# A gather that waits for one slot more: five of six places in use in layer 0

## The chip, the cores and the metric

One Trainium2 chip, all 8 cores (cores 0 to 3 on one die, 4 to 7 on the other). Every core runs the same program on its own share of the tokens, and no core waits for another. The metric is the time of one execution in device microseconds (us), taken on the slowest core.

## What is computed

A decoder trunk of two layers over 256 tokens of 1,024 features, in float32. Layer 0 mixes tokens with a state-space scan, layer 1 with windowed attention. After each mixer comes a PEER block, the part that matters here: for every token, 8 heads choose 16 experts each out of 16,384. An expert is one row of `peer_u` and one row of `peer_v`.

```python
def expert_block(args):
    xc, idc, gc = args
    act = jax.nn.gelu(jnp.einsum('td,tkd->tk', xc, u_tab[idc])) * gc
    return jnp.einsum('tk,tkd->td', act, v_tab[idc])
```

So a token needs 128 rows of each table, picked by its own indices: a dot product with the row of `u`, a GELU and a gate, and a weighted sum of the rows of `v`.

## The kernel before

**Shares.** A core puts out 32 tokens. Attention looks back over 128 tokens, so layer 0's PEER is computed on each core for 160 tokens, in five groups of 32 (`SEEN = 5`, groups 0 to 4, called g in the code). Layer 1's PEER is computed for the core's own 32 tokens, as group 5. Cores at the start of the sequence have groups with absent tokens, whose indices lie out of bounds and fetch nothing. The table `PART_OF_CORE` gives core 3 the fifth share (no token absent), core 2 the fourth share (32 of its 128 older tokens absent), core 1 the last (none absent) and core 0 the first (all older tokens absent).

**A slot.** The 32 tokens of a group have 4,096 (token, expert) pairs. They are fetched in 32 slots, s = 0 to 31, of 128 rows: partition p holds one row of a table in which the rows of `u` and `v` stand side by side, so a gather is 128 x 2,048 floats, 1,048,576 bytes. The slots of all groups are numbered n = 32 g + s, from 0 to 191 (`ORDER`, `GATHER_AT`); 160 belong to layer 0.

**The places.** `gathered` has `GATHERS = 6` places in SBUF, of which slot n takes place n % 6. GpSimd (POOL) issues the gathers in the order of n (lines 760 to 769), in a loop of its own that does nothing else. Ahead of the slots s = 0 and 16 it waits for the indices (`s_ids`). Ahead of every gather from n = 6 on it waits for `s_vsum`, the count of the slots that TensorE has summed.

**The two users of a place.** VectorE (DVE), in `dots`, waits for a slot's landing (`s_got`), forms the dot products with the `u` half (line 1476, 1.22 us) and counts `s_dot`. Slots go in pairs (`BATCH = 2`): after the dot of the odd slot ScalarE (ACT) applies the GELU (line 972), and VectorE, in `weigh`, multiplies by the gate and spreads the two weights out (lines 1487, 1489, `s_spread`). TensorE (PE), in `expert_sum`, then adds up the `v` halves of both slots of the pair, eight matmul records to a slot (line 1974), and counts `s_vsum` after each.

**What stands beside it.** VectorE's program has further work written in between the dots, by slot number (`beside`): the routing (top-16, indices, gates) of the next group after every even slot, columns of the conditioning matrix (`late_columns`, line 1133, one 512 KB load of SyncE each), angles, squares and the like. TensorE has the tokens of the next group after slot 29 (`tokens`, line 1957): it waits there for all 32 dots of the group, and the sums of slots 30 and 31 are written behind it. The first dot of the next group waits for those tokens in turn. SyncE (SP) loads the columns and layer 1's weights; the last twelve blocks go into the six places once the last slots of layer 0 are done with them (`load_late`, line 684).

**Layer 1.** Between group 4 and group 5 stands the attention layer, with some 55 us in which no gather is issued; then group 5 runs in the same way as the others.

Of the kernel before, what the change touches and what calls it, by code (L numbers as in the profile page):

```python
# [42 lines left out]
SEEN = 5  # L43
# [13 lines left out]
GATHERS = 6  # L57
# [98 lines left out]
def build(nc, x_t, own_mask_d, c_col_d, c_row_d, b_cond, norms, ident_d, time_d, w_cond0, w_cond, w_in, w_glu, w_out,  # L156
# [3 lines left out]
    with ctx:  # L160
# [3 lines left out]
        def sem(name):  # L164
            return ctx.enter_context(nc.semaphore(name))
# [21 lines left out]
        def area(at, *shape, dt=None):  # L187
            n = 1
            for s in shape:
                n *= s  # L190
            v = big[:, at:at + n]
            if dt is not None:
                v = v.bitcast(dt)
            if len(shape) == 2:
                return v.rearrange("p (a b) -> p a b", a=shape[0])
            if len(shape) == 3:
                return v.rearrange("p (a b c) -> p a b c", a=shape[0], b=shape[1])
            if len(shape) == 4:
                return v.rearrange("p (a b c d) -> p a b c d", a=shape[0], b=shape[1], c=shape[2])
            return v  # L200
# [222 lines left out]
        s_vsum = sem("s_vsum")  # L423
# [145 lines left out]
        def load_place(eng, kind, n):  # L569

            k, use = place_of(kind, n)
            if use:
                before, m = PLACE_USERS[k][use - 1]
                eng.wait_ge(s_rpe if before == "row" else s_cdone, m + 1)
            elif FREE_BY[k]:
                eng.wait_ge(*FREE_BY[k])
            eng.dma_start(PLACES[k], w_cond0[2 * KC + n] if kind == "row" else w_cond[n])\  # L577
                .then_inc(in_place(kind, n)[0], 16)

        def shuffle(eng, half, quads, arrived):  # L580

            eng.wait_ge(s_evac, 4 * half + 4)
            chunks = slice(4 * half, 4 * half + 4)
            for q in quads:
                for g in range(2):
                    for i in range(STEP):
                        to, at = 64 * (q % 2) + 16 * i, 32 * q + 16 * g
                        eng.dma_start(u_steps[to:to + 16, chunks, q // 2, g], uT[at:at + 16, chunks, i]).then_inc(arrived, 16)  # L588
# [136 lines left out]
        @block.gpsimd  # L725
        def _(pool):
            nc.gpsimd.memset(ones[:], 1.0).then_inc(s_ones, 1)
            nc.gpsimd.memset(eps_sb[:, 0:1], TWO_PI / 4).then_inc(s_ones, 1)
            nc.gpsimd.memset(eps_sb[:, 1:2], MAGIC).then_inc(s_ones, 1)
            nc.gpsimd.memset(eps_sb[:, 2:3], 1e-6).then_inc(s_ones, 1)  # L730


            nc.gpsimd.memset(c_pad[:], 0.0).then_inc(s_ones, 1)
            nc.gpsimd.memset(halves[:], 0.0).then_inc(s_ones, 1)
            pool.wait_ge(s_ones, 6)
            nc.gpsimd.memset(halves[0:64, 0:1], 1.0).then_inc(s_ones, 1)
            pool.wait_ge(s_ones, 7)
            nc.gpsimd.memset(halves[64:P, 1:2], 1.0).then_inc(s_ones, 1)
            pool.wait_ge(s_ones, 8)
            nc.gpsimd.memset(decay[:, :, :, 0:1], 0.0).then_inc(s_ones, 1)  # L740
            nc.gpsimd.memset(scan_cols[:, 0:2], 0.0).then_inc(s_zero, 1)
            pool.wait_ge(s_ms, 1)
            nc.gpsimd.memset(area(20480, 2048), 0.0).then_inc(s_zero, 1)
            pool.wait_ge(s_cpe, max(FIRST_SLOTS) + 1)
            for n, k in enumerate(C_SETS):
                if n == 2:
                    pool.wait_ge(s_blast, 2)
                    pool.wait_ge(s_into, KC)
                nc.gpsimd.memset(area(20480 + 2048 * k, 2048), 0.0).then_inc(s_zero, 1)
            shuffle(pool, 0, range(2, QUAD), s_ustep[1])  # L750
            pool.wait_ge(s_plain, SLOTS + 2)
            nc.gpsimd.memset(area(14336, 2048), 0.0).then_inc(s_zero, 1)
            pool.wait_ge(s_plain, KC)
            nc.gpsimd.memset(area(16384, 2048), 0.0).then_inc(s_zero, 1)
            pool.wait_ge(s_ustep[1], HALF_BY_POOL)
            shuffle(pool, 1, range(QUAD), s_ustep[1])
            for n in range(AHEAD, EARLY_COLS):
                load_place(pool, "early", n)

            for n, (g, s) in enumerate(ORDER):  # L760
                if s % TOPK == 0:
                    pool.wait_ge(s_ids, 2 * g + s // TOPK + 1)

                if n >= GATHERS:
                    pool.wait_ge(s_vsum, n - GATHERS + 1)
                nc.gpsimd.indirect_dma_start(  # L766
                    gathered[:, n % GATHERS], None, UV_TAB[g // SEEN],
                    bass.IndirectOffsetOnAxis(ids[:, g % 3, s:s + 1], 0),
                    bounds_check=N_EXPERTS - 1, oob_is_err=False).then_inc(s_got[n % GATHERS], 16)
# [352 lines left out]
        def _(dve):  # L1122
# [34 lines left out]
            def inverse_root(k):  # L1157

                _, root_k, rstd_k = NORM_MEM[k]
                dve.wait_ge(s_std, k + 1)  # L1160
                width = T if k == 0 else KEYS_N
                do(v.reciprocal(rstd_k[:, 0:width], root_k[:, 0:width]))
# [555 lines left out]
        def _(pe):  # L1718
# [242 lines left out]
            def expert_sum(g, meanwhile=None):  # L1961

                if g >= 2:
                    pe.wait_ge(s_ytok, g - 1)

                for s in range(EXPERT_SLOTS):
                    n = GATHER_AT[g, s]
                    k = n % GATHERS
                    pe.wait_ge(s_got[k], 16 * (early_got[k] + n // GATHERS + 1))
                    for b, (first, _) in enumerate(SLOT_BATCHES[g]):  # L1970
                        if s == first:
                            pe.wait_ge(s_spread, BATCHES_BEFORE[g] + b + 1)
                    for q in range(QUAD):
                        done = mm(sums(g)[OWN * q:OWN * q + OWN], spread[:, g % 2, s],  # L1974
                                  gathered[:, k, D + QUARTER * q:D + QUARTER * q + QUARTER],
                                  start=s == 0, stop=s == EXPERT_SLOTS - 1)
                    done.then_inc(s_vsum, 1)
                    if meanwhile is not None:
                        meanwhile(s)
# [345 lines left out]
```

## Time and profile before

| | |
|---|---|
| median of 3 runs | 918.78 us (914.83 to 920.09) |
| the profiled execution's own time | 924.75 us |
| its span on the slowest core, core 3 | 923.0 us |
| spans of the other cores | 800.1 to 884.6 us |
| busy on core 3: PE, DVE, ACT, POOL | 48%, 67%, 17%, 27% |
| HBM read by core 3 | 304.07 MB, 330 GB/s over the span |
| gathers' queue (q0), other loads' queue (q1), share of the 16 engines' span | 67.0%, 28.3% |

The profile comes from one execution. Its rows name engines, source lines and tiles; times on a timeline count from the start of core 3's span. On core 3 the five groups of layer 0 take the stretch from 216 to 761 us, layer 1's the one from 819 to the end. A gather's row on POOL is the time in which its descriptors are written (0.99 us), not the transfer. What a timeline row has in brackets is the idle time of its engine just before it, and what ended it. A row of busy time by stretch holds the stretch, its length, the busy time of PE, PEld, DVE, ACT and POOL with their instructions, the granted TensorE clock as a share, the mean busy share of the 16 DMA engines, and the GB/s that they moved. The dot of a slot starts within 0.1 us of the landing where VectorE stood waiting for it; otherwise it starts when VectorE gets to it.

### The profile page before, as it was taken

What the parts mean: (1) busy time and instruction counts of PE and PEld (TensorE: products, weight loads), DVE (VectorE), ACT (ScalarE), POOL (GpSimd) and SP (SyncE); (2) the same over time, 40 slices, a digit from 0 to 9 for tenths busy, and PEclk for the clock granted to TensorE, in tenths of its full rate; (3) what the DMA queues carried; (4) which work ended last, traced back from release to release, by engine and by line L of the source; (5) the groups of instructions that cost most, each with busy time, mean ns of one, the idle gap of its engine ahead of it and who ended that gap; (6) DMA issues with size and microseconds to landing.
All of it is one profiled execution on the core that took longest, in us unless ns stands there. A gap on an engine that the chain in (4) does not pass through costs nothing.

```text
span 923.0 us, 10992 instructions; the slowest of 8 cores (800.1 to 923.0 us)
## 1 busy us (share of the span) xinstructions
PE 443.1 (48%) x3964; PEld 249.4 (27%) x3964; DVE 615.5 (67%) x1527; ACT 161.4 (17%) x379; POOL 248.7 (27%) x290
## 2 busy tenths in 40 slices
PE   3896889874133244324444353323434444713435
PEld 1384468773011021102111121101221112301113
DVE  7793975578466657675874648766556548897665
ACT  6773212122001010111011010011021003110001
POOL 1258021202132332332332232233322200023331
PEclk9997889988555555555656565555555755665557
DMA  8997989989999999999999999999999989999995
GB/s 272 331 318 195 292 258 318 311 293 324 343 342 333 337 326 347 339 352 376 342 352 356 351 378 369 340 368 360 340 347 355 346 300 335 319 325 332 352 410 229
DMA packets 60181, 304.92 MB, mean 330 GB/s; under 512 B 9440, under 2 KB 10848, under 8 KB 35552
## 3 DMA queue, kind: packets, MB, share of 16 engines
q0 software_dynamic: 33360, 216.29, 67.0%
q1 hardware_dynamic: 26048, 87.23, 28.3%
q10 hardware_dynamic: 720, 0.71, 0.3%
q8 instruction: 31, 0.51, 0.3%
q14 instruction: 22, 0.18, 0.1%
HBM read 304.07 MB, written 0.13 MB: 330 GB/s over the span
## 4 chain that ended last, share of the span: by engine, by line
DMA 50%; PE 22%; DVE 16%; issue 9%; ACT 1%; POOL 1%; SPq 0%; POOLq 0%; DVEq 0%; ACTq 0%
DMA big<-uv_tab,big 44%; PE upper L1974 5%; DVE big L1476 5%; PE lower L1730 3%; PE lower L1822 3%; DMA big<-w_cond 3%; DMA ring<-w_out 2%; PE lower L1786 2%; DVE cond_late L1133 1%; POOL big L766 1%; PE inner L1957 1%; PE upper L1864 1%; DVE big L1489 1%; DMA ring<-w_glu 1%; PE inner L2087 1%
## 5 line engine op out<-in xcount | busy, mean ns | idle before, releaser
L1974 PE MATMUL upper<-big 128*32 128x256 f32 x1536 | 189.1, 607 | 394.6 <-DVE big L1489 394.4
L766 POOL DMA_INDIRECT big<-uv_tab,big x192 | 193.7, 1009 | 527.9 <-PE upper L1974 386.1
L1974 PEld LDWEIGHTS upper<-big 128*32 128x32 f32 x1536 | 62.9, 150 | 506.8 <-issue 505.5
L1476 DVE SCALAR_TENSOR_TENSOR pT_before<-big,inner 128x1024 bf16<-128x1024 f32 x96 | 117.2, 1221 | 105.1 <-DMA big<-uv_tab,big 91.7
L1476 DVE SCALAR_TENSOR_TENSOR big<-big,inner 128x1024 bf16<-128x1024 f32 x96 | 117.2, 1221 | 102.0 <-DMA big<-uv_tab,big 74.0
L972 ACT ACTIVATE act_gelu<-big 128x2 f32<-128x2 f32 (+1 forms) x98 | 19.9, 203 | 537.6 <-DVE big L1476 532.1
L1730 PE MATMUL lower<-big,ring 128*128 128x160 f32 x384 | 59.9, 315 | 9.5 <-ACT big L811 4.8
L1730 PEld LDWEIGHTS lower<-big,ring 128*128 128x128 f32 x384 | 56.3, 201 | 12.7 <-issue 8.0
L1133 DVE SCALAR_TENSOR_TENSOR big<-big,c_row 128x1024 f32<-128x1024 f32 x30 | 35.8, 1219 | 2.2 <-DMA big<-w_cond 2.2
L577 POOL DMA_DIRECT2D big<-w_cond x27 | 14.3, 530 | 78.8 <-DVE big L1133 45.2
L1133 DVE SCALAR_TENSOR_TENSOR cond_late<-cond_late,c_row 128x1024 f32<-128x1024 f32 x27 | 32.6, 1220 | 0.0
L1957 PE MATMUL inner<-ident,big 128*128 128x128 f32 x96 | 19.1, 380 | 17.5 <-DVE big L1476 16.6
L1487 DVE TENSOR_TENSOR act_gelu<-act_gelu,big 128x2 f32<-128x2 f32 (+1 forms) x98 | 15.6, 159 | 16.3 <-ACT act_gelu L972 16.2
L1753 PE MATMUL inner<-big,c_pad 128*32 128x512 f32 x64 | 17.4, 698 | 17.8 <-DMA big<-w_cond 17.8
L1133 DVE SCALAR_TENSOR_TENSOR cring<-cring,c_row 128x1024 f32<-128x1024 f32 x21 | 25.3, 1221 | 0.4 <-DMA cring<-w_cond 0.3
L588 POOL DMA_DIRECT2D big<-big x48 | 24.4, 522 | 4.2 <-ACT big L817 4.2
L1489 DVE TENSOR_TENSOR big<-big,act_gelu 128x64 f32<-128x64 f32 (+1 forms) x98 | 21.9, 224 | 3.4
L1957 PEld LDWEIGHTS inner<-ident,big 128*128 128x128 f32 x96 | 17.7, 284 | 20.9 <-issue 19.9
L1822 PE MATMUL lower<-big,ring 128*128 128x256 f32 x80 | 18.0, 380 | 0.7 <-DVE big L1298 0.7
L1822 PEld LDWEIGHTS lower<-big,ring 128*128 128x128 f32 x80 | 15.0, 190 | 2.9 <-issue 0.9
L1327 DVE TENSOR_TENSOR prod<-inner,big 128x512 f32<-128x512 f32 x8 | 5.5, 688 | 14.1 <-PE inner L1837 14.1
L1383 DVE MAX8 big<-big 128x8 f32<-128x128 f32 (+1 forms) x36 | 10.9, 330 | 5.2 <-ACT big L941 4.6
(345 smaller groups left out, 743.3 us busy)
## 6 DMA issues: line engine op xcount, KB each, us to landing
cring<-w_cond SPq DMA_DIRECT2D x33, 512.0 KB, 9.3
big<-w_cond POOLq DMA_DIRECT2D x27, 512.0 KB, 10.3
cond_late<-w_cond SPq DMA_DIRECT2D x27, 512.0 KB, 9.4
big<-w_cond SPq DMA_DIRECT2D x24, 512.0 KB, 14.7
ring<-w_glu SPq DMA_DIRECT2D x8, 512.0 KB, 7.2
ring<-w_out SPq DMA_DIRECT2D x8, 512.0 KB, 9.7
ring<-peer_wq SPq DMA_DIRECT2D x8, 512.0 KB, 9.7
big<-peer_wq SPq DMA_DIRECT2D x8, 512.0 KB, 8.2
```

Source lines behind the costliest of these rows:

```text
L588: eng.dma_start(u_steps[to:to + 16, chunks, q // 2, g], uT[at:at + 16, chunks, i]).then_inc(arrived, 16)
L766: nc.gpsimd.indirect_dma_start(gathered[:, n % GATHERS], None, UV_TAB[g // SEEN], bass.IndirectOffsetOnAxis(ids[:, g % 3, s:s + 1], 0), bo ...
L972: nc.scalar.activation(act_gelu[:, g % 2, slots], act_sum[:, g % 2, slots], ACT.Gelu_apprx_tanh)\
L1133: v.scalar_tensor_tensor(blk, blk, 1.0, c_row[:], ALU.mult, ALU.mult, accum_out=cond[:, col:col + 1])\
L1476: v.scalar_tensor_tensor(dump[n % 2], gathered[:, k, 0:D], 1.0, h_tok, ALU.mult, ALU.mult, accum_out=act_sum[:, g % 2, s:s + 1]).then_inc( ...
L1489: v.tensor_tensor(spread[:, g % 2, slots], select.unsqueeze(1).broadcast_to([P, end - first, OWN]), act_gelu[:, g % 2, slots].unsqueeze(2) ...
L1730: last = mm(bank[m % 2][:, 0:KEYS_N], block_tile(AT[name] + m)[:, kc], src[:, kc], start=kc == 0, stop=kc == KC - 1)
L1753: last = mm(bank[4 + n][at:at + 32, :], c_pad[:, kc], first_slots[k][:, half * 512:half * 512 + 512], start=kc < 2, stop=kc >= KC - 2)
L1786: last = mm(bank[vec_n % 2][at:at + 32, :], c_pad[:, kc], PLACES[ROW_PLACES[n]][:, half * 512:half * 512 + 512], start=kc < 2, stop=kc >= ...
L1822: last = mm(bank[m % 2][:, 0:T], block_tile(m)[:, kc], h0[:, kc], start=kc == 0, stop=kc == KC - 1)
L1957: last = mm(bank[TOK_BANKS[ch // 4]][:, (ch % 4) * P:(ch % 4) * P + P], sq_part[:, ch], ident[:], start=True, stop=True)
L1974: done = mm(sums(g)[OWN * q:OWN * q + OWN], spread[:, g % 2, s], gathered[:, k, D + QUARTER * q:D + QUARTER * q + QUARTER], start=s == 0, ...
```

## The change

The gather of slot n waited until slots 0 to n - 6 were summed: n - 5 of them, the last of which had held its place. In layer 0 it now waits for one slot more, n - 5. Group 5 keeps the old count. The place that a slot goes into, the order of the gathers and every other wait stay, and so do all tiles and sizes.

```diff
                 if n >= GATHERS:
-                    pool.wait_ge(s_vsum, n - GATHERS + 1)
+                    pool.wait_ge(s_vsum, n - GATHERS + (2 if g < SEEN else 1))
                 nc.gpsimd.indirect_dma_start(
                     gathered[:, n % GATHERS], None, UV_TAB[g // SEEN],
```

No instruction moves on any engine: only the number in the waits of gathers 6 to 159 is another. With slots summed in pairs, this is what a sum lets go, for the pair of slots 2b and 2b + 1:

| sum of | before | now |
|---|---|---|
| slot 2b | gather of 2b + 6 (even) | gather of 2b + 5 (odd) |
| slot 2b + 1 | gather of 2b + 7 (odd) | gather of 2b + 6 (even) |

## Rows read from the trace of the kernel before

**Rows 1.** The page: its first line, and the chain of waits by line.
```profile
span 923.0 us, 10992 instructions; the slowest of 8 cores (800.1 to 923.0 us)
...
DMA big<-uv_tab,big 44%; PE upper L1974 5%; DVE big L1476 5%; PE lower L1730 3%; PE lower L1822 3%; DMA big<-w_cond 3%; DMA ring<-w_out 2%; PE lower L1786 2%; DVE cond_late L1133 1%; POOL big L766 1%; PE inner L1957 1%; PE upper L1864 1%; DVE big L1489 1%; DMA ring<-w_glu 1%; PE inner L2087 1%
```

**Rows 2.** The view of the cores: span and mean granted clock of one.
```profile
core 7: 884.6 us, clock 0.658
```

**Rows 3.** The page's costliest groups: the gathers on POOL.
```profile
L766 POOL DMA_INDIRECT big<-uv_tab,big x192 | 193.7, 1009 | 527.9 <-PE upper L1974 386.1
```

**Rows 4.** Busy time by stretch, core 3; last columns DMA share, GB/s.
```profile
216.00:330.00 114.00, 31.32 (x311) 12.20 (x314) 68.11 (x201) 9.59 (x26) 33.88 (x34) 0.53 0.99 337
330.00:713.00 383.00, 151.52 (x1147) 64.74 (x1140) 249.00 (x646) 45.13 (x105) 117.11 (x117) 0.55 0.99 353
```

**Rows 5.** The same view, core 2.
```profile
216.00:330.00 114.00, 31.78 (x312) 11.86 (x310) 68.92 (x201) 10.36 (x25) 34.47 (x35) 0.52 0.99 337
330.00:713.00 383.00, 167.88 (x1274) 71.57 (x1274) 269.07 (x695) 46.18 (x113) 126.88 (x126) 0.56 0.79 308
```

**Rows 6.** The same view, core 1.
```profile
330.00:713.00 383.00, 167.35 (x1266) 71.30 (x1266) 267.44 (x690) 46.20 (x113) 125.08 (x124) 0.57 0.99 388
```

**Rows 7.** The view of line 766, core 3, all 192 gathers.
```profile
DMA to landing us min/median/max: 6.9/12.1/27.8
```

**Rows 8.** The same view, core 2.
```profile
DMA to landing us min/median/max: 6.2/10.8/27.2
```

**Rows 9.** The same view, core 3, only the gather issued at 340.09.
```profile
DMA to landing us min/median/max: 7.9/7.9/7.9
```

**Rows 10.** Timeline, 408 to 424: a pair in the middle of group 1.
```profile
412.54 0.99 POOL L766 DMA_INDIRECT big<-uv_tab,big  x1 [5.03 <-PE upper L1974]
...
420.31 1.22 DVE L1476 SCALAR_TENSOR_TENSOR big<-big,inner 128x1024 bf16<-128x1024 f32 x1 [0.58 <-DMA big<-uv_tab,big]
```

**Rows 11.** Timeline, four stretches: the starts of groups 1 to 4.
```profile
340.09 0.99 POOL L766 DMA_INDIRECT big<-uv_tab,big  x1 [7.06 <-PE upper L1974]
...
345.40 1.22 DVE L1476 SCALAR_TENSOR_TENSOR big<-big,inner 128x1024 bf16<-128x1024 f32 x1 [0.25 <-DVE big L1398]
...
438.34 0.99 POOL L766 DMA_INDIRECT big<-uv_tab,big  x1 [6.06 <-PE upper L1974]
...
443.04 1.22 DVE L1476 SCALAR_TENSOR_TENSOR big<-big,inner 128x1024 bf16<-128x1024 f32 x1
...
547.46 0.99 POOL L766 DMA_INDIRECT big<-uv_tab,big  x1 [9.11 <-PE upper L1974]
...
555.88 1.22 DVE L1476 SCALAR_TENSOR_TENSOR big<-big,inner 128x1024 bf16<-128x1024 f32 x1 [0.98 <-DVE big L1398]
...
650.68 0.99 POOL L766 DMA_INDIRECT big<-uv_tab,big  x1 [6.91 <-PE upper L1974]
...
655.58 1.22 DVE L1476 SCALAR_TENSOR_TENSOR big<-big,inner 128x1024 bf16<-128x1024 f32 x1 [1.67 <-DMA big<-uv_tab,big]
```

**Rows 12.** Timeline, four stretches where a sum came late.
```profile
369.25 1.36 POOL L766 DMA_INDIRECT big<-uv_tab,big  x1 [5.99 <-PE upper L1974]
...
374.62 1.21 DVE L1476 SCALAR_TENSOR_TENSOR big<-big,inner 128x1024 bf16<-128x1024 f32 x1
...
460.04 0.99 POOL L766 DMA_INDIRECT big<-uv_tab,big  x1 [4.09 <-PE upper L1974]
...
466.01 1.22 DVE L1476 SCALAR_TENSOR_TENSOR big<-big,inner 128x1024 bf16<-128x1024 f32 x1 [0.48 <-DMA big<-uv_tab,big]
...
574.17 0.99 POOL L766 DMA_INDIRECT big<-uv_tab,big  x1 [5.65 <-PE upper L1974]
...
579.98 1.22 DVE L1476 SCALAR_TENSOR_TENSOR big<-big,inner 128x1024 bf16<-128x1024 f32 x1
...
734.20 0.99 POOL L766 DMA_INDIRECT big<-uv_tab,big  x1 [8.98 <-PE upper L1974]
...
740.03 1.22 DVE L1476 SCALAR_TENSOR_TENSOR big<-big,inner 128x1024 bf16<-128x1024 f32 x1 [2.09 <-DMA big<-uv_tab,big]
```

## The prediction

> **What bounds the kernel now.** I read the page first, then the cores, the busy time by stretch, the view of line 766, and the timeline at the places where the new wait bites. On the slowest core, 3, the chain of waits runs for 44% of the span through the landing of a gather [rows 1]; nothing else in it has over 5%. Two thirds of the span are not bounded by an engine but by the transfers and by the loop that lets them go. Core 3 has 39 us on the next one: 923.0 against 884.6 [rows 2]. So the sum is made on core 3.
>
> From 216 to 713 us its DMA engines are busy to 0.99 [rows 4]. It moves 337 GB/s in group 0, and 353 after. Core 2 beside it falls from 0.99 to 0.79 there, because a part of its rows is absent [rows 5]. Core 1, whose neighbour fetches next to nothing in this stretch, moves 388 GB/s at the same 0.99 [rows 6]. So what core 3 gets depends on what core 2 draws. POOL stands idle for 386.1 us behind the sums of line 1974 [rows 3]: the wait that the change touches is the one that really holds the gathers back, and it does bite. A gather takes 6.9 us from issue to landing at the least, 12.1 at the median [rows 7]. The median is mostly standing in line behind gathers issued earlier, so a later issue costs nothing as long as the line is longer than the delay.
>
> **The change, part by part.** Nothing is added or removed but a number in 154 waits. By the table of releases there are two kinds.
>
> *Even slots* were let go by the sum of slot 2b and now by that of 2b + 1, which comes about 1 us later: POOL's second issue of a pair started 1.26 us behind the first anyway. I put this at nothing, since the odd gather now goes ahead of it and its own landing comes after that one's.
>
> *Odd slots* were let go by the second sum of the pair before, and now by the first sum of this one. That is nearly a whole pair later, some 5 us (a pair takes 2 x 3.3 = 6.6 us, by the count below, and the two sums of a pair end about 1 us apart). Where does the gather land then? Take the moment at which POOL issues behind the first sum of a pair. Before, this issue was slot 2b + 6's; now it is slot 2b + 5's, with at most the gathers 2b + 3 and 2b + 4 ahead of it. It can't land sooner than an issue into a short line takes. I take 6.9 us for that, core 3's own shortest [rows 7] (the gather issued at 574.17). If issue + 6.9 is later than the start of that slot's dot before, the difference is lost: the DMA engines run dry, and being the bound they don't get it back. The dot's start is what counts, not the landing, since VectorE is sometimes late itself.
>
> *In the middle of a group* the cover holds. Slot 27 of group 1: the issue is at 412.54, + 6.9 = 419.4, and the dot started at 420.31 [rows 10]. The margin is 0.9 us, and most pairs look like this one. What covers the wait is the two gathers ahead, at 3.3 us each (383 us for 117 gathers [rows 4]).
>
> *At the start of a group* it doesn't. The sums of slots 30 and 31 stand behind the tokens of the next group, so the gather of slot 3 of the next group, which went out well ahead of this gap, now waits for its end. The four starts [rows 11]: 340.09 + 6.9 = 346.99 against a dot at 345.40, 1.6 late; 438.34 + 6.9 against 443.04, 2.2 late; 547.46 + 6.9 = 554.36 against 555.88, nothing; 650.68 + 6.9 against 655.58, 2.0 late. Sum 5.8 us.
>
> *Where VectorE's work beside the dots delays a pair's sum,* the same happens in the middle of a group. I found four such places [rows 12]: 369.25 + 6.9 = 376.15 against 374.62, 1.5; 460.04 + 6.9 against 466.01, 0.9; 574.17 + 6.9 against 579.98, 1.1; 734.20 + 6.9 against 740.03, 1.1. Sum 4.6 us. Together 10.4 us.
>
> *What comes back.* First, core 2 has the same wait and closer landings, so it falls behind more. I choose twice as much, 20 us, an estimate. Its 383 us become 403 and its share goes from 0.79 to 0.75 or 0.76. When its share went from 0.99 to 0.79, core 3 gained 16 GB/s [rows 4, 5], 0.8 for each hundredth; so now 2.4 of 353, or 0.7% of 383 us: 2.6 us back. Second, in a gap of the gathers the column loads can run. In 383 us core 3 moves 353 GB/s = 135 MB, and 117 gathers of 1.05 MB are 123 MB of it [rows 4]; the other 9% can use 9% of the gaps, 1.0 us.
>
> *Behind the wait.* Only further gathers stand behind it on POOL. Who waits for them are the dots and sums already counted. Layer 1's count is unchanged, and its first gathers wait for indices long after the last sums of layer 0, so the shift of layer 0's end is handed on one to one, neither grown nor won back.
>
> Sum: 10.4 - 2.6 - 1.0 = **+6.8 us**. The profiled execution took 924.75 us (its span is 923.0) and would take 931.5; it lies 6 us above the median of the runs. On the median, 918.78 + 6.8 = **925.5 us**, 0.7% slower. Below 0.5%, 4.6 us, a measurement of this kernel can't tell a change from none.
>
> **The bounds** come from the one disputed number, the shortest landing. With core 2's 6.2 [rows 8] the starts give 0.9 + 1.5 + 1.3 = 3.7 and the late sums 0.8 + 0.2 + 0.4 + 0.4 = 1.8; less 3.6 that leaves 2 us. With the 7.9 that the gather issued at 340.09 took [rows 9], which had a line to stand in, the starts give 8.8 and the late sums 8.6: 17 us, with nothing given back. I stay at 6.9 because the case to be costed is a gather of core 3 with two ahead of it, and the 6.9 was one.
>
> **The rivals.**
>
> *1. The issue is hidden anyway: 919 us.* The places would only have held gathers that stood in line. For it speaks the median landing of 12.1 us, nearly twice the shortest. Against it, the eight places above are worked out with the shortest landing seen. The Trainium skill ("DMA: Bandwidth & Descriptors", on the anatomy of one DMA on the GpSimd path) has a fixed 2.0 us and the bytes at 436 GB/s for such a transfer, which is an estimate of 4.4 us for this one; by it every one of the eight differences is below zero and the change costs nothing. No gather of this trace landed in less than 6.9 us.
>
> *2. Every pair runs dry: 940 us or more.* The margin in the middle of a group is 0.9 us, so it is gone from a landing of 7.8 us on. At 8.4 us some 48 of the 64 pairs of groups 1 to 4 would lose 0.6 us each, 29 us, of which a third may come back as the landings come closer in turn: +20. Against it: with fewer gathers in flight on both cores, the landings should get shorter, not longer.
>
> *3. Faster, 911 us: core 2 pays and core 3 gains.* Core 2 is 39 us ahead and not the end. If its share fell to 0.70 instead of 0.76, core 3 would get 7 GB/s more, 2% of 383 us or 8 us; and with a landing of 6.2 its own loss would be 5.5 at most, and less if the line in front of it moves faster. It decides from a share of core 2 of about 0.72 on. For it: the two cores moved 337 + 337 = 674 GB/s together with both at 0.99 and 353 + 308 = 661 after, so they seem to be near a common bound, and what one leaves the other could take. Against it: the trace has core 3 gain only 16 of the 29 GB/s that core 2 gave up. The Trainium skill ("HBM Reference", the specifications for TRN2) has two neighbouring cores share some 716 GB/s of one memory, while one alone reaches about 425; by that rule a core gets back all that its neighbour leaves, up to its own limit, and this rival would be the likeliest. The trace agrees on the sharing, and not on the full amount.
>
> *4. The change does nothing,* because another wait ends last. POOL's idle time is put down to line 1974 [rows 3], so I count this in with rival 1.
>
> **How the numbers follow.** My forecast, a few exposed landings and 2 to 17 us, gets 0.5; rival 1 (with 4) 0.2; rival 2 0.13; rival 3 0.17. The forecast's own range is 920 to 936, with about a third of it under 4.6 us. Faster by over 0.5% is most of rival 3: 0.14. Within 0.5% are rival 1, a third of the forecast and the rest of rival 3: 0.38. Slower is what remains: 0.48. The range reaches from 914, into rival 3, to 938, short of rival 2's price.
>
> **What would show it.** POOL's issues in layer 0 pair up as odd, even, 1.26 us apart. The idle time of POOL behind line 1974 rises. The median landing falls from 12.1 to about 10 us, and the shortest stays between 6 and 7. The dot of slot 3 starts some 2 us later against its group's start in three of four groups. Core 3's group 4 ends about 7 us later, and the stretches behind it have their old lengths. Core 2's DMA share falls to 0.76 or so, and core 3's GB/s changes by under 1%. The forecast is wrong if the shortest landing of layer 0 is above 7.8 us, if core 2's share falls below 0.72, or if the pairs in the middle of a group come further apart than before.

## The result, and the profile after

The changed kernel took 938.51 us at the median of four runs (935.48 to 944.79), the kernel before 918.99 us (914.83 to 920.09). The ratio is 1.0202, with a 95% interval of 1.0164 to 1.0241: 19.5 us, or 2.0%, slower. The forecast was 6.8 us slower, with 17 us as the upper bound of its own case. On its base of 918.78 us the ratio gives 937.3 us, the very end of the range that it gave, 914 to 938 us.

The two profiled executions show only a part of this. That of before was a long one (924.75 us, 6 above its median), that of after a short one (935.48 us, 3 below its median), so the traces differ by 10.7 us and not by 19.5. Part of the excess of the trace of before lies ahead of the first dot, which starts at 227.9 us there and at 220.0 to 226.9 in every other run. Stretches between two dots are free of it. Sizes below are taken from the timed ratios where there is one, and from traces for where the time lies.

The page of the changed kernel, its first line, the chain of waits by line, and POOL's gathers, to set beside [rows 1] and [rows 3]:

```profile
span 933.7 us, 10992 instructions; the slowest of 8 cores (812.2 to 933.7 us)
...
DMA big<-uv_tab,big 41%; DVE big L1476 6%; PE upper L1974 6%; PE lower L1730 3%; PE lower L1822 3%; DMA big<-w_cond 3%; DMA ring<-w_out 2%; PE inner L1957 2%; DVE cond_late L1133 1%; PE lower L1786 1%; DVE big L1489 1%; DVE cring L1133 1%; PE upper L1864 1%; DMA ring<-w_glu 1%; PE inner L2087 1%
...
L766 POOL DMA_INDIRECT big<-uv_tab,big x192 | 195.8, 1020 | 536.7 <-PE upper L1974 399.1
```

Of the chain, 41% now runs through the landings of gathers instead of 44%, and the dots and sums have 6% each instead of 5%: the way round through VectorE and TensorE has a part in it. POOL's idle time behind the sums rose from 386.1 to 399.1 us. The view of the cores shows what the forecast had not counted on:

```profile
core 1: 913.5 us, clock 0.650
core 2: 907.3 us, clock 0.652
core 3: 933.7 us, clock 0.640
...
core 7: 925.5 us, clock 0.642
```

Core 7, at 884.6 us before [rows 2], is 41 us later, four times the 10.7 us that core 3 lost in the same pair of traces. Busy time by stretch, cores 3, 2 and 1 of the changed kernel, in the order and with the columns of [rows 4 to 6] (for core 1 the second stretch alone):

```profile
216.00:330.00 114.00, 31.19 (x307) 11.27 (x305) 69.05 (x198) 10.34 (x25) 34.27 (x35) 0.52 0.99 335
330.00:713.00 383.00, 145.93 (x1118) 62.72 (x1118) 243.65 (x634) 43.80 (x103) 114.83 (x115) 0.53 0.96 345
```
```profile
330.00:713.00 383.00, 152.61 (x1163) 63.61 (x1166) 254.57 (x659) 44.66 (x107) 121.38 (x120) 0.56 0.75 285
```
```profile
330.00:713.00 383.00, 151.34 (x1150) 65.13 (x1150) 249.70 (x647) 44.22 (x105) 116.61 (x117) 0.55 0.94 354
```

Group 0 is unchanged (0.99). In the stretch of the groups after it core 3's DMA engines fell from 0.99 to 0.96 of the time and from 353 to 345 GB/s. Core 1, whose neighbour is quiet, fell from 388 to 354 GB/s. Cores 2 and 3 together fell from 661 to 630.

The timeline of the changed kernel on core 3: two starts of a group, as in [rows 11], then the slot of [rows 10], then a pair that the forecast had not listed (slot 19 of group 3).

```profile
337.31 0.99 POOL L766 DMA_INDIRECT big<-uv_tab,big  x1 [6.73 <-PE upper L1974]
...
343.58 1.22 DVE L1476 SCALAR_TENSOR_TENSOR big<-big,inner 128x1024 bf16<-128x1024 f32 x1 [1.64 <-issue]
...
657.91 0.99 POOL L766 DMA_INDIRECT big<-uv_tab,big  x1 [8.69 <-PE upper L1974]
...
663.81 1.22 DVE L1476 SCALAR_TENSOR_TENSOR big<-big,inner 128x1024 bf16<-128x1024 f32 x1 [2.71 <-DMA big<-uv_tab,big]
...
411.99 0.99 POOL L766 DMA_INDIRECT big<-uv_tab,big  x1 [4.49 <-PE upper L1974]
...
418.88 1.22 DVE L1476 SCALAR_TENSOR_TENSOR big<-big,inner 128x1024 bf16<-128x1024 f32 x1 [0.30 <-DMA big<-uv_tab,big]
...
606.36 0.99 POOL L766 DMA_INDIRECT big<-uv_tab,big  x1 [5.70 <-PE upper L1974]
...
614.11 1.22 DVE L1476 SCALAR_TENSOR_TENSOR big<-big,inner 128x1024 bf16<-128x1024 f32 x1 [1.17 <-issue]
```

From the issue of an odd slot's gather to its dot it takes 6.3 and 5.9 us at the two starts, 6.9 us in the slot of [rows 10], just the forecast's figure, and 7.8 us in the last. Over the odd slots from 7 on, the median is 7.7 to 9.6 us by group, 8.4 over groups 1 to 4. So the slot that the forecast took as typical was one of the good ones.

### The profile page after: what moved, and what is told of

Its sections match the earlier page's. It is cut to its first block, busy times and chain, and to the rows that moved or that the text cites. A ratio compares the mean times of both kernels' runs of the same rounds, so it can differ in the third digit from the quotient of the medians.

```text
span 933.7 us, 10992 instructions; the slowest of 8 cores (812.2 to 933.7 us)
## 1 busy us (share of the span) xinstructions
PE 438.2 (47%) x3964; PEld 246.7 (26%) x3964; DVE 615.8 (66%) x1527; ACT 161.3 (17%) x379; POOL 250.7 (27%) x290
## 4 chain that ended last, share of the span: by engine, by line
DMA 47%; PE 22%; DVE 18%; issue 10%; ACT 1%; POOL 1%; SPq 0%; POOLq 0%; DVEq 0%; ACTq 0%
DMA big<-uv_tab,big 41%; DVE big L1476 6%; PE upper L1974 6%; PE lower L1730 3%; PE lower L1822 3%; DMA big<-w_cond 3%; DMA ring<-w_out 2%; PE inner L1957 2%; DVE cond_late L1133 1%; PE lower L1786 1%; DVE big L1489 1%; DVE cring L1133 1%; PE upper L1864 1%; DMA ring<-w_glu 1%; PE inner L2087 1%
## 5 line engine op out<-in xcount | busy, mean ns | idle before, releaser
L766 POOL DMA_INDIRECT big<-uv_tab,big x192 | 195.8, 1020 | 536.7 <-PE upper L1974 399.1
L1327 DVE TENSOR_TENSOR prod<-inner,big 128x512 f32<-128x512 f32 x8 | 5.5, 687 | 15.3 <-PE inner L1837 15.3
L1837 PE MATMUL inner<-big 64*64 64x64 f32 x256 | 7.3, 249 | 13.4 <-DMA big<-big 8.2
```

Of the source, the lines that this page charges most:

```text
L766: nc.gpsimd.indirect_dma_start(gathered[:, n % GATHERS], None, UV_TAB[g // SEEN], bass.IndirectOffsetOnAxis(ids[:, g % 3, s:s + 1], 0), bo ...
```

## The experiments

Two theories were on record from here on. **A** is the prediction: only the starts of groups and the late sums cost. **B**: the release of a gather, its landing, its dot and the sums form a loop, which with five places spans two pairs; it sets a floor of some 6 us under the time of a pair, and wherever the transfers alone would make a pair shorter, the floor bites. The length of a pair is always read from the start of one odd dot to the next.

All sizes are ratios to runs of the kernel before on the same chip. Its median in these sessions was 921.6 to 921.8 us. The diffs stand against the kernel before unless the text says otherwise.

**Odd slots only.**

```diff
-                    pool.wait_ge(s_vsum, n - GATHERS + 1)
+                    pool.wait_ge(s_vsum, n - GATHERS + (2 if g < SEEN and s % 2 else 1))
```

> Only odd slots of layer 0 wait for one slot more; even slots keep their old count. Theory A (the prediction: only the group starts and the late sums cost, and only through odd slots): the whole effect of the change is here. The change measured +19.5 us on the median, so +17 to +20 us over the kernel before. Theory B (the short-line landing of nearly every pair is late): the same +17 to +20 us, since B too puts it on odd slots. Rival C (the even slots matter as well, since a later even issue pushes everything behind it): clearly less, +8 to +14 us.

Measured: 1.0221 (1.0195 to 1.0247), +20.4 us. The whole effect on the time is in the odd slots. C, under which even slots matter too, falls for the slowest core.

**Even slots only,** with `s % 2 == 0` in the same place.

> Only even slots of layer 0 wait for one slot more, about 1 us; odd slots keep their old count. Theories A and B: 0 to +2 us over the kernel before. Rival C: +5 to +10 us.

Measured: 1.0003 (0.998 to 1.0026). On core 3, which sets the time, an issue 1 us later costs nothing: the forecast's term of zero is shown there. It is not free on the cores with faster transfers. By the medians of their spans cores 1, 2, 5, 6 and 7 ended 7 to 11 us later (core 1 at 879.1 instead of 870.9 us, core 6 at 880.2 instead of 868.7), all still well ahead of core 3.

**The four starts only.**

```diff
-                    pool.wait_ge(s_vsum, n - GATHERS + 1)
+                    pool.wait_ge(s_vsum, n - GATHERS + (2 if 0 < g < SEEN and s == 3 else 1))
```

> Only the gather of slot 3 of groups 1 to 4 waits for one slot more, four gathers of 160. Theory A (the prediction): 5.8 us less what comes back, +4 to +6 us, over half of what it predicted for the change. Theory B: the same +4 to +6 us, but then a quarter of the +19.5 us measured. If the four starts alone give +12 us or more, the starts were mis-sized and not the pairs in between.

Measured: 1.0069 (1.0044 to 1.0094), +6.4 us. The timeline of this kernel around the start of group 1, and below it the same two dots (slot 31 of group 0, slot 3 of group 1) in the kernel before:

```profile
329.81 1.22 DVE L1476 SCALAR_TENSOR_TENSOR big<-big,inner 128x1024 bf16<-128x1024 f32 x1 [1.41 <-DMA big<-uv_tab,big]
...
338.04 0.99 POOL L766 DMA_INDIRECT big<-uv_tab,big  x1 [0.27 <-issue]
...
344.26 1.22 DVE L1476 SCALAR_TENSOR_TENSOR big<-big,inner 128x1024 bf16<-128x1024 f32 x1 [2.85 <-issue]
```
```profile
333.18 1.22 DVE L1476 SCALAR_TENSOR_TENSOR big<-big,inner 128x1024 bf16<-128x1024 f32 x1 [1.60 <-DMA big<-uv_tab,big]
```

The stretch between them went from 12.2 (345.40 [rows 11] less 333.18) to 14.5 us. At the other three starts it went from 11.7, 15.4 and 11.8 to 13.6, 16.9 and 13.8. That is 7.7 us in all, against the forecast's 1.6 + 2.2 + 0 + 2.0: right in size, but for the third, where it had nothing and 1.5 was lost. In the changed kernel itself the four stretches grew by 4.6 us.

**All but the starts,** with `2 if g < SEEN and not (g and s == 3) else 1`.

> All gathers of layer 0 wait for one slot more, but for slot 3 of groups 1 to 4, which keep their old count. Theory A: the four late sums only, +3 to +5 us over the kernel before. Theory B: +13 to +16 us, the changed kernel's +19.5 less the four starts.

Measured: 1.0166 (1.0128 to 1.0203), +15.3 us. A had 3 to 5 us for this. The two parts, 6.4 and 15.3, make up the change within their intervals. The error of the forecast lies here.

**Four places,** with `3 if g < SEEN else 1`.

> Gathers of layer 0 wait for two slots more than before (n - 4): four of six places in use. Theory B (a loop of issue, landing, dot and sums that spans two pairs and sets a floor under the pair's period): with the change, cores 1, 2 and 7 showed a period of about 6.0 us in groups 1 and 3 where they had 5.5 before. Here the even gather goes out first and the odd one 1.26 us behind it in the same two pairs, and lands 2.5 us behind it, so the floor rises from 6.0 to about 6.7 us, above core 3's own 6.2 to 6.6. Expected +45 to +65 us over the kernel before, and cores 1 and 3 with nearly the same spans. Theory A (the prediction: only starts and late sums): about twice the 10 us that it had for one slot, +15 to +25 us.

Measured: 1.0934 (1.0891 to 1.0978), +86 us. A is far off. B's direction is there. Its mark, cores 1 and 3 with nearly the same spans, is met by half: cores 1, 2 and 3 took 979.5, 995.6 and 1008.2 us, where it was 871.8, 883.7 and 923.0 before. The size is a third above B's upper figure. Busy time by stretch of this kernel, core 3 and then core 1, shows DMA engines that are no longer the bound on either:

```profile
330.00:713.00 383.00, 127.10 (x986) 54.13 (x986) 214.46 (x577) 37.28 (x85) 98.39 (x99) 0.54 0.84 298
```
```profile
330.00:713.00 383.00, 131.33 (x1022) 55.97 (x1022) 222.18 (x593) 37.70 (x87) 103.68 (x103) 0.55 0.85 312
```

By the dots of the timeline a pair took 7.2, 8.4, 7.5 and 8.3 us in groups 1 to 4 on core 3, where B had 6.7. The dots also say where the time went. The four starts of groups (last dot of a group to slot 3 of the next) grew from 51.1 to 69.5 us, the pairs from there to slot 31 from 373.6 to 432.0, group 0 from 105.3 to 110.9 and group 5 from 86.2 to 91.5. The pairs alone, 58 us, are within B's 45 to 65; the starts, 18 us, are what its text names no term for. That the pairs are above 6.7 may come from VectorE's work beside the dots (in the kernel before, too, pairs are longest in groups 2 and 4, 7.0 and 7.3 us against 6.1 and 6.3); no run tests that.

**The wait in layer 1 instead of layer 0,** with `1 if g < SEEN else 2`.

> The wait for one slot more in group 5 (layer 1) instead of layer 0; layer 0 as before. There core 3's pairs take 5.6 us (from the dots of the kernel before, 828 to 914 us). Theory B: the floor of about 6.0 us holds here as well, 0.4 us for each of 15 pairs, +5 to +8 us. Theory A: no start of a group with a gap, no long work beside the dots: 0 to +2 us.

Measured: 1.0025 (0.9991 to 1.0058), +2.3 us: too near to both theories to decide by the time. The trace decides. The timeline of core 1, whose neighbour has ended but for the first 15 us, shows the first and the last odd dot of group 5, in the kernel before and then in this one:

```profile
786.06 1.22 DVE L1476 SCALAR_TENSOR_TENSOR big<-big,inner 128x1024 bf16<-128x1024 f32 x1
...
863.27 1.22 DVE L1476 SCALAR_TENSOR_TENSOR big<-big,inner 128x1024 bf16<-128x1024 f32 x1 [1.01 <-DMA big<-uv_tab,big]
```
```profile
788.74 1.22 DVE L1476 SCALAR_TENSOR_TENSOR big<-big,inner 128x1024 bf16<-128x1024 f32 x1
...
878.91 1.22 DVE L1476 SCALAR_TENSOR_TENSOR big<-big,inner 128x1024 bf16<-128x1024 f32 x1 [0.56 <-DMA big<-uv_tab,big]
```

Fifteen pairs went from 77.2 to 90.2 us, from 5.15 to 6.01 each. This group has no start behind tokens and little work beside its dots, so the floor of B is seen by itself. One turn of the loop on core 1, from an odd dot through the issue that its pair's first sum lets go to that gather's own dot:

```profile
849.59 1.22 DVE L1476 SCALAR_TENSOR_TENSOR big<-big,inner 128x1024 bf16<-128x1024 f32 x1 [1.18 <-DMA big<-uv_tab,big]
...
853.56 0.99 POOL L766 DMA_INDIRECT big<-uv_tab,big  x1 [3.00 <-PE upper L1974]
...
861.64 1.22 DVE L1476 SCALAR_TENSOR_TENSOR big<-big,inner 128x1024 bf16<-128x1024 f32 x1 [2.94 <-DMA big<-uv_tab,big]
```

It takes 4.0 us from the dot to the issue and 8.1 from the issue to the dot, 12.1 us for two pairs; these are also the medians of the group. In the kernel before, two pairs took 9.9 us at the median in the same place. The floor holds for two pairs together: the dot between these two started at 854.64, so one pair took 5.1 us and the other 7.0.

On core 3 the group went from 86.2 to 91.7 us, 5.5 us, as B had it. The 2.3 us of the median have an interval of -0.8 to +5.3, and the group takes 83.7 to 88.1 us on core 3 in other traces with the old wait there, so the two figures don't contradict each other, nor does the time alone show the 5.5.

**Slots one by one.** Here the loop is shortened and the wait stays: each slot of layer 0 is weighed and summed by itself, and the tokens stand one slot later. The diff is against the changed kernel.

```diff
-SLOT_BATCHES = [[(_s, _s + BATCH) for _s in range(0, EXPERT_SLOTS, BATCH)]] * (SEEN - 1) + [LAST_BATCHES] * 2
+SLOT_BATCHES = [[(_s, _s + 1) for _s in range(EXPERT_SLOTS)]] * SEEN + [LAST_BATCHES]
...
-                for b in range(len(SLOT_BATCHES[g])):
-                    gelu_experts(g, b)
+                for slot in range(len(SLOT_BATCHES[g])):
+                    gelu_experts(g, slot)
+                    b = slot // 2 if slot % 2 else -1
...
-                    if s == EXPERT_SLOTS - BATCH - 1 and g + 1 < SEEN:
+                    if s == EXPERT_SLOTS - 2 and g + 1 < SEEN:
```

> The changed kernel with slots weighed and summed one by one in layer 0 instead of in pairs; the tokens of the next group stand after slot 30 instead of 29. An even slot is summed before the odd dot instead of after it. Theory B: the loop of an odd gather gets its release some 3 us earlier, and the gather of slot 3 goes out ahead of the tokens, so most of the +19.5 us comes back: 0 to +8 us over the kernel before, the rest being the price of 80 more weighings (0.7 us each on VectorE, mostly in its idle time). If the loss had another cause than the loop (fewer requests in flight lower the rate), it stays at +15 us or more.

Measured: 0.9979 (0.9959 to 0.9999), 2 us *faster* than the kernel before, and by the two ratios some 20 us faster than the changed one, with the same wait for n - 5. Busy time by stretch, core 3:

```profile
330.00:713.00 383.00, 168.68 (x1145) 54.45 (x1144) 265.88 (x763) 55.54 (x163) 120.80 (x117) 0.55 0.99 352
```

The 0.99 and the 352 GB/s are back. So five places are enough when each is held for a shorter time. The edit moves two things, the sums of even slots and the tokens, and no run separates them. In its trace the four starts took 53.6 us (55.7 in the changed kernel, 51.1 before) and the pairs behind them 371.2 us (381.1 and 373.6).

**Slots one by one with six places.** The same diff on the kernel before.

> The same single slots on the kernel before, with all six places. The line in front of the DMA engines is long already (share 0.99 on core 3), so theory B expects little from an earlier release: -4 to +4 us. Clearly slower, +8 us or more, would give the price of the 80 more weighings.

Measured: 0.9988 (0.9964 to 1.0012), no difference, so the further weighings cost nothing that shows in the time. Core 1 came down from 871.8 to 864.9 us and core 7 from 884.6 to 872.3, but core 3 was at 917.8 in its trace. Its DMA engines were at 0.99 and 352 GB/s, as in the kernel before: it already drew what it can get beside core 2.

**A quiet neighbour.** On cores 0, 2, 4 and 6 all expert indices are out of bounds, in both layers: 128 tokens are computed without their experts. It was run once on the kernel before, with six places, and once on the changed kernel.

```diff
-        used = (token >= T - n) & (token > T - OWN - 128)
+        used = (token >= T - n) & (token > T - OWN - 128) & (core >= 4)
```

> The kernel before with a quiet neighbour: on cores 0, 2, 4 and 6 every expert index lies out of bounds, in both layers, so their gathers fetch no row (the expert sums of those 128 tokens are left out); cores 1, 3, 5 and 7 do all their work. If the neighbour's traffic is what stretches core 3's pairs (6.2 to 7.3 us in the kernel before, 5.5 on core 1), core 3 comes down to core 1's span: 865 to 880 us, -5% against the kernel before. If core 3 is slow for a reason of its own, it stays above 900 us.

> The changed kernel with the same quiet neighbour. Theory B: with pairs of 5.5 us in most of groups 1 to 4 the floor of 6.0 us bites nearly everywhere, so the change costs all four full cores, core 3 among them, what it cost core 1: +35 to +45 us over the quiet kernel with six places (about 905 to 920 us), more than twice its price beside a busy neighbour. Core 3's group 5 keeps its length, since no late neighbour stands in its way. Theory A: starts and late sums only, +7 to +15 us over the quiet kernel with six places.

Measured against the kernel before: 0.9292 (0.926 to 0.9324) with six places, 0.9751 (0.972 to 0.9782) with the change; by their medians 856.97 and 898.56 us, so the change costs 41.6 us beside a quiet neighbour and 19.5 beside a busy one. The view of the cores, core 3, and its busy time by stretch, six places first:

```profile
core 3: 846.7 us, clock 0.664
```
```profile
216.00:330.00 114.00, 41.72 (x370) 17.39 (x378) 82.93 (x237) 11.60 (x30) 40.75 (x41) 0.53 1.00 402
330.00:713.00 383.00, 164.31 (x1244) 68.69 (x1228) 269.99 (x688) 51.87 (x127) 119.08 (x118) 0.57 0.99 391
```
```profile
core 3: 894.8 us, clock 0.651
```
```profile
330.00:713.00 383.00, 148.75 (x1150) 61.60 (x1150) 248.83 (x643) 43.97 (x104) 118.70 (x119) 0.56 0.95 358
```

B had 35 to 45 us, A 7 to 15. Core 3 with six places came down by 76 us, lower than the 865 to 880 expected: core 1's neighbour, the model for it, still works in group 0 and layer 1. Group 0 of core 3 took 84.5 us from its first dot to its last, where it was 105.3 in the kernel before (103.5 on core 1). With the change it took 96.2 us beside the quiet neighbour, and 103.8 beside the busy one, no more than before. In these two cases the lost place is dearer where the transfers are faster.

## Why the prediction was right in its direction and short in its size

The direction was right and the time fell just at the end of the stated range. That end was a margin towards rival 2, not a result of the forecast's own sum, so it is luck that the range held. The forecast's own sign of being wrong, pairs in the middle of a group further apart than before, came true. Core 3's distance to the next core was 38 us (923.0 less 884.6), not 39, which changes nothing.

- **That the wait bites, and only on odd slots:** shown for the slowest core, by the even and the odd slots apart (1.0003 and 1.0221).
- **The starts of groups, 5.8 us before what comes back:** right. Alone they cost 6.4 us, by the mechanism named.
- **"In the middle of a group the cover holds":** this step failed. The rest of the wait, for which the forecast had 4.6 us at four places, cost 15.3 us. The term that was mis-sized is the landing of 6.9 us. It was too long for an empty line (5.9 to 6.3 us from issue to dot at three of the four starts in the changed kernel), where the gather ahead had gone out 7 to 10 us earlier. At the odd slots from 7 on the gather ahead had gone out only 4.8 us earlier at the median, less than any landing on this core took, so it was still in transfer; there the median was 8.4 us. The margin of 0.9 us was gone at 7.8, as the forecast says under rival 2. With 6.9 us its rule finds, over all odd slots from 5 on of groups 1 to 4, only five small places beside its four, 2.9 us. With 8.4 us it finds 24, and more than was lost, since it counts one delay again at the next pair. For the same reason its upper bound of 17 us was too low: it put the 7.9 us into eight places alone.
- **The pairs in the trace.** From the dot of slot 3 to that of slot 31 of groups 1 to 4 there are 56 pairs on core 3. They took 373.6 us in the kernel before and 373.5 to 376.3 in the three other traces without the odd slots' wait there; 381.1 in the changed kernel, 386.2 with all but the starts, 387.8 with odd slots only. So 7 to 14 us were lost in them. Their mean before was 6.7 us, above the floor of 6.0, but 23 of the 56 took less than 6.0, and lacked 11.7 us of it together. A mean over pairs hides this. The floor holds for two pairs together and not strictly: 16 of the 56 are still below 6.0 in the changed kernel. What makes one pair short and the next long was not tested.
- **What comes back, 2.6 us from core 2:** core 2's share fell from 0.79 to 0.75, as worked out. Core 3's GB/s, divided by its own DMA share, went from 353 / 0.99 = 357 to 345 / 0.96 = 359, and the forecast had 2.4 more; with shares given to 0.01, the trace can't tell this gain from none. Its GB/s over the stretch fell by 2%, where the forecast had under 1%. And a neighbour that is late also ends late, which the forecast left out.
- **"Handed on one to one":** not quite. Group 5 of core 3, first to last dot, took 86.2 us before, 88.5 in the changed kernel, 91.4 and 91.5 with all but the starts and with four places, and 84.6 with the starts alone. It follows how long core 2 still runs beside it (core 2's span less the start of core 3's group 5, each from its own core's start): in these five traces 55, 71, 85, 87 and 46 us. With a quiet neighbour it took 77.6 and 75.7 us, with no growth at all. So 2 to 5 us of the loss are core 2's traffic, later than before, beside core 3's last group.
- **Rival 1 (hidden, 4.4 us to a landing):** falls. The Trainium skill's fixed 2 us plus bytes at 436 GB/s ("DMA: Bandwidth & Descriptors", on the anatomy of one DMA) makes every place of the forecast free. The traces don't agree with that for a gather of 128 rows: from issue to dot none was below 5.9 us on core 3 after the change, nor below 5.3 us on cores 1, 3, 5 and 7, which fetch all their rows, in any run. The forecast's "no gather of this trace" under 6.9 us holds for core 3 alone; core 2 had one of 6.2 [rows 8].
- **Rival 2 (every pair runs dry, +20):** nearest, in size and in its premise. It put the landing into a short line at 8.4 us, and 8.4 is the median measured. The argument against it, that fewer gathers in flight land sooner, is true of all gathers together (from issue to dot 12.8 us at the median in layer 0 before, 9.6 after), but it says nothing of the short line, which is what a gather issued late meets. Not every pair lost: group 0 kept its 105 and 104 us.
- **Rival 3 (faster):** core 2 did pay, 24 us, but core 3 gained nothing that the shares can tell. The Trainium skill ("HBM Reference", the specifications for TRN2) has the two cores share one memory's bandwidth; the quiet neighbour agrees (353 against 391 GB/s on core 3). That what one core leaves only helps another that has gathers out to take it is an argument and was not tested; here both ran short in the same way.

What stays open is what makes pairs short and long, and why a pair with four places took 7.2 to 8.4 us instead of B's 6.7.

## What to carry to other kernels

To see whether a ring of buffers is deep enough, don't set the mean period against the latency. Take the time from a use to the issue that it lets go, add the time from issue to use with one transfer ahead, and divide by the rounds that the ring spans (here 4.0 + 8.1 over two pairs). Then sum what each shorter round lacks. Here this is rough: it gives 11.7 us for the 56 pairs of core 3, where 7 to 14 were lost, 27.7 us for those of core 1 (35.7 lost), and 29.1 us for core 3 beside a quiet neighbour (33.6 lost). Holding a buffer for a shorter time can be worth as much as having another one: summing slots one by one, with the tokens one slot later, bought back the lost place and its 20 us. And look at the cores that are not the slowest: cores 1, 5 and 7 lost some 41 us in the traces from the same edit, and told the mechanism more clearly than the one that sets the time.

## What the runs showed of the hardware

- The busy share of the DMA engines can understate what a short line costs. On core 1 it fell from 0.99 to 0.94, but the rate from 388 to 354 GB/s: per busy share from 392 to 377. With a quiet neighbour it was 395 to 377 on core 3, with four places 367 on core 1. So for one place nearly half of the loss of rate is not seen as idle time. Beside the busy core 2 it was not so: core 3 had 357 before and 359 after. Why was not tested.
- Two neighbouring cores (2 and 3), both at 0.99, moved 337 GB/s each in group 0. Beside a quiet neighbour core 3 moved 402 in the same stretch, at 1.00. The share alone doesn't tell which of the two bounds holds.
- A gather of 128 rows, 1 MiB, took 5.3 us or more from issue to use on the cores that fetch all their rows. In the changed kernel it took 5.9 to 6.3 us on core 3 where the gather ahead had gone out 7 us or more earlier, and 8.4 us at the median where it had gone out some 5 us earlier. On core 1 in group 5, with its neighbour at rest, the latter took 8.1 us.
